# Up projections of two feed-forward stages as seven block products over 1024 rows, with streamed weights

## The diff under test

Two 512-row halves of a block of 1024 rows, `H` and `G`, and the two 512-wide halves of the width are the two sides of a 2x2 block product with the 2x2 blocks of `w1` and `w3` of one column block f. The product is formed by seven block products instead of eight, after Strassen and Winograd. Four blocks of 1024 rows take the place of eight chunks of 512. One column block f of one block of rows is a unit, `n`.

- PE does seven products of four matmuls per unit, into three pairs of banks `X`, `Y`, `Z` (`pe_unit`). The third (`pe_p3`) is put into the unit that follows.
- Sums of the moving side: `dve_sums` makes `S` and overwrites half of `G`, once per block of rows, for every second row tile.
- Sums of the weight side: for each unit GpSimd makes four of the seven stationary operands in bf16 from fp32 (`pool_prep`), ScalarE casts the other three (`act_prep`), into a ring of three. SP loads each f's fp32 weights, 1 MB, into one of two staging buffers (`sp_load_w`), again for every block of rows.
- Results: ScalarE copies the first product out (`v1`), VectorE forms `u2`, `r7`, `c12`, `c22`, `c21` and the two products with the Silus (`dve_unit`).
- `w2` is still loaded once per stage on GpSimd's queue, one DMA in each of the units 2 to 13 of the first block (in C: after attention's last rows are stored).
- Eight rows are normed and turned ahead of a block, in the order 0, 4, 1, 5, 2, 6, 3, 7. In stage A all eight are loaded first, ahead of the weights but one; in C this lies in attention's last chunk, and so do the first two units' weight sums (there VectorE casts in ScalarE's place).
- In attention keys and buffers get other places, K of chunk 2 is loaded later, and chunk 6's output projection is done within 6 tenths of the last chunk instead of 7. SP's first loads for B wait for `p3` and `m2` of the last unit of A.

The core of the diff (the rest is places in the SBUF, names of semaphores and the same steps under new row numbers):

```diff
-                for k in range(8):
-                    ins = mm(e, self.pa[n % 2][:, :], self.w13(f, 0, k), self.hT[:, k, :], k == 0, k == 7)
-                ins.then_inc(F.pa, 1)
-                if n >= 2:
-                    e.wait_ge(F.aT, n - 1)
-                for k in range(8):
-                    ins = mm(e, self.pb[n % 2][:, :], self.w13(f, 1, k), self.hT[:, k, :], k == 0, k == 7)
...
+    def pe_product(self, e, out, n, block, moving, first):
+        rg = self.ring[(n - self.n0) % 3]
+        for k in range(4):
+            ins = e.matmul(out[n % 2][:, :], lhsT=rg[:, block, k, :], rhs=moving[:, k, :], start=first and k == 0,
+                           stop=k == 3, skip_group_check=True)
+        return ins
...
+    def pe_unit(self, e, n, f, i):
...
+        e.wait_ge(F.wc, 2 * n + 2)
+        if n >= 2:
+            e.wait_ge(F.m2, n - 1)
+        self.pe_product(e, self.X, n, 0, self.H[:, 0:4, :], True).then_inc(F.p1, 1)
...
+        e.wait_ge(F.wt, 3 * n + 3)
+        if n >= 2:
+            e.wait_ge(F.m1, n - 1)
+        self.pe_product(e, self.Y, n, 5, self.S[:, 1, :, :], True).then_inc(F.p6, 1)
+        if f > 0:
+            self.pe_p3(e, n - 1)
+        if n >= 2:
+            e.wait_ge(F.sil2, n - 1)
...
+        self.pe_product(e, self.Z, n, 4, self.G[:, 0:4, :], True).then_inc(F.p7, 1)
+        e.wait_ge(F.v1, n + 1)
+        self.pe_product(e, self.X, n, 1, self.H[:, 4:8, :], False).then_inc(F.p2, 1)
+        e.wait_ge(F.u2, n + 1)
+        self.pe_product(e, self.Y, n, 3, self.S[:, 0, :, :], False).then_inc(F.p5, 1)
+        e.wait_ge(F.r7, n + 1)
+        self.pe_product(e, self.Z, n, 6, self.G[:, 4:8, :], False).then_inc(F.p4, 1)
...
+    def sp_load_w(self, e, n):
...
+        if nl >= 2:
+            e.wait_ge(self.F.wc, 2 * (n - 1))
+            e.wait_ge(self.F.wt, 3 * (n - 1))
+        e.dma_start(out=self.stg[nl % 2][:, :, :, :], in_=self.w13d[:, nl % NFF, :, :, :]).then_inc(self.s_w[nl % 2], 16)
...
+    def pool_prep(self, e, n):
...
+        e.wait_ge(self.s_w[nl % 2], self.w_base + 16 * (nl // 2 + 1))
+        if nl >= 3:
+            e.wait_ge(self.F.p3, n - 2)
+        e.tensor_tensor(out=rg[:, 3:5, :, :], in0=st[:, 1, :, :].rearrange("p (m k) f -> p m k f", m=2), in1=st[:, :, 0:4, :],
+                        op=ALU.subtract).then_inc(self.F.wt, 1)
+        e.wait_ge(self.F.wt, 3 * n + 1)
+        e.tensor_tensor(out=rg[:, 5, :, :], in0=rg[:, 4, :, :], in1=st[:, 0, 0:4, :], op=ALU.add).then_inc(self.F.wt, 1)
+        e.wait_ge(self.F.wt, 3 * n + 2)
+        e.tensor_tensor(out=rg[:, 6, :, :], in0=st[:, 0, 4:8, :], in1=rg[:, 5, :, :], op=ALU.subtract).then_inc(self.F.wt, 1)
...
         for i in range(self.i0, self.i0 + 4):
             for f in range(NFF):
                 n = i * NFF + f
+                e.wait_ge(F.p1, n + 1)
...
+                e.activation(out=self.v1[n % 2][:, :], in_=self.X[n % 2][:, :], func=AF.Copy).then_inc(F.v1, 1)
+                if f > 0:
+                    self.act_sil2(e, n - 1)
+                self.act_prep(e, n + 2)
+                e.wait_ge(F.p2, n + 1)
...
+                e.activation(out=self.sil[0][n % 2][:, :], in_=self.X[n % 2][:, :], func=AF.Silu).then_inc(F.sil1, 1)
```

More of the change, by code:

```diff
@@ L138, in banks @@
+        self.Y = [ps("Y%d" % i, [128, 512], F32) for i in range(2)]
+        self.Z = [ps("Z%d" % i, [128, 512], F32) for i in range(2)]
+        if not self.p:
             self.tp = [ps("tp%d" % i, [128, 8, 128], BF16) for i in range(2)]
[L139 to L174, removed]
+    def w2(self, h, f):
+        if self.p and h == 1 and f >= 16:
+            return self.W2t[1][1][:, f - 16, :]
+        return self.W2t[h][0][:, f, :]
@@ new lines, in pool_body @@
+        for i in range(self.i0, self.i0 + 4):
+            b, nxt = 8 * (i - self.i0), not self.last_block(i)
+            for f in range(NFF):
+                self.pool_prep(e, NFF * i + f + 2)
+                if b == 0 and 2 <= f < 14:
+                    self.pool_w2(e, f - 2)
+                if f in (14, 16) and nxt:
+                    self.pool_norm(e, b + 8 + (f - 14) // 2)
+            if nxt:
+                self.pool_norm(e, b + 10)
+                self.pool_norm(e, b + 11)
+            for s in range(8):
+                if self.p:
+                    self.pool_fin(e, b + s)
+                if s < 4 and nxt:
+                    self.pool_norm(e, b + 12 + s)
@@ L325, in act_fin @@
+    def act_fin(self, e, gl, before):
+        e.wait_ge(self.F.xadd, 2 * (self.g0 + gl) + 2)
+        e.wait_ge(self.F.sq, self.g0 + before)
         if gl > 0:
@@ L328, in act_fin, with act_sil2 @@
                      accum_out=self.ssq2[:, gl:gl + 1]).then_inc(self.s_sq2, 1)
+    def act_sil2(self, e, n):
+        e.wait_ge(self.F.c21, n + 1)
+        if n >= 2:
+            e.wait_ge(self.F.m2, n - 1)
+        e.activation(out=self.sil[1][n % 2][:, :], in_=self.Z[n % 2][:, :], func=AF.Silu).then_inc(self.F.sil2, 1)
     def act_body(self, e):
         F = self.F
-        for i in range(self.i0, self.i0 + NCH):
+        for i in range(self.i0, self.i0 + 4):
+            b, nxt = 8 * (i - self.i0), not self.last_block(i)
@@ L588, in pool_first @@
     def pool_first(self, e, before):
-        last = NFF * (NCH - 1)
-        e.wait_ge(before.F.pb, last + 11)
+        e.wait_ge(before.F.p3, 88)
         for i in range(4):
```

582 lines of the change are left out of this document (355 added, 227 removed).

## What the kernel has to compute

```python
def swiglu(h, w1, w3, w2):
    return (jax.nn.silu(h @ w1) * (h @ w3)) @ w2

x = x + 0.5 * swiglu(rmsnorm(x, ffn1_norm_g[l]), ffn1_w1[l], ffn1_w3[l], ffn1_w2[l])
x = x + hybrid_mixer(rmsnorm(x, mix_norm_g[l]), ...)
x = x + 0.5 * swiglu(rmsnorm(x, ffn2_norm_g[l]), ffn2_w1[l], ffn2_w3[l], ffn2_w2[l])
return rmsnorm(x, final_norm_g)
```

## Where the time went without the edit

| | |
|---|---|
| time before, median of 3 runs | 2905.18 us (2903.36 to 2926.41) |
| profiled execution, slowest core (core 3) | span 2907.1 us |
| spans of the 8 cores in it | 2892.4 to 2907.1 us |
| mean granted TensorE clock by core | 0.982 to 0.989 |
| PE busy | 2759.6 us, 95% |
| VectorE, ScalarE, GpSimd busy | 31%, 35%, 12% |
| DMA | 235.70 MB moved, mean 81 GB/s |

### Its profile

How to read it: one execution, slowest core, us unless ns; L and a number is a source line. 1 busy time by engine, 2 the same in 40 slices (tenths; PEclk the granted TensorE clock), 3 DMA queues, 4 the chain that set the end, 5 groups by cost and what they waited for, 6 DMA issues and landing times.

```text
span 2907.1 us, 46608 instructions; the slowest of 8 cores (2892.4 to 2907.1 us)
## 1 busy us (share of the span) xinstructions
PE 2759.6 (95%) x17224; PEld 1353.1 (47%) x17224; DVE 913.2 (31%) x1415; ACT 1006.9 (35%) x1410; POOL 349.8 (12%) x533
## 2 busy tenths in 40 slices
PE   5999999999998999998899999888999999999998
PEld 2444444444444444445555555543444444444443
DVE  1212222222121478874322211221222323323222
ACT  1110211201102254545789999941121121121211
POOL 3000000000000334442110000030000100000000
PEclk9999999999999999997999999998999999999999
DMA  9822022020114344345422111159402202012011
GB/s 189 138 87 87 4 84 75 13 87 30 58 59 96 94 141 132 107 110 163 133 91 75 45 53 59 67 113 191 109 6 82 80 8 87 30 59 87 10 49 51
DMA packets 95179, 235.70 MB, mean 81 GB/s; under 512 B 10736, under 2 KB 46192, under 8 KB 94448
## 3 DMA queue, kind: packets, MB, share of 16 engines
q1 hardware_dynamic: 80720, 192.79, 20.1%
q0 software_dynamic: 14240, 39.93, 8.6%
HBM read 204.59 MB, written 68.03 MB: 94 GB/s over the span
## 4 chain that ended last, share of the span: by engine, by line
PE 76%; ACT 7%; issue 5%; DVE 4%; DMA 4%; POOL 4%; another core or an unknown queue 0%; DVEq 0%; ACTq 0%; POOLq 0%; SPq 0%
PE C_py L33 11%; PE A_py L33 10%; PE C_pa L33 10%; PE C_pb L33 10%; PE A_pa L33 10%; PE A_pb L33 10%; ACT D_PT L1214 7%; PE D_pS L33 6%; PE B_pP L33 3%; PE D_pO L33 2%; PE D_pY L33 2%; DMA C_W13b<-f2w 2%; DMA A_W<-f1w 1%; POOL B_gr L612 1%; DVE D_xres L1265 1%
## 5 line engine op out<-in xcount | busy, mean ns | idle before, releaser
L1214 ACT ACTIVATE D_PT<-D_pS 128x1024 bf16<-128x1024 f32 x576 | 516.9, 950 | 88.4 <-PE D_pS L33 80.7
L33 PE MATMUL D_pS<-D_qc,D_K 70*128 70x512 bf16 (+3 forms) x1152 | 340.3, 370 | 46.1 <-ACT D_PT L1214 38.8
L338 ACT ACTIVATE A_sil<-A_pa 128x512 f32<-128x512 f32 x176 | 105.2, 598 | 777.4 <-PE A_pa L33 777.4
L33 PE MATMUL A_pa<-A_hT,A_W 128*128 128x512 bf16 x1408 | 336.1, 382 | 16.7 <-DMA A_W<-f1w 15.1
L33 PE MATMUL A_pb<-A_hT,A_W 128*128 128x512 bf16 x1408 | 333.9, 380 | 0.0
L33 PE MATMUL A_py<-A_W2h,A_aT 128*128 128x512 bf16 x1408 | 312.2, 380 | 0.0
L377 DVE TENSOR_TENSOR A_aT<-A_sil,A_pb 128x512 bf16<-128x512 f32 x176 | 121.1, 688 | 499.4 <-PE A_pb L33 499.4
L338 ACT ACTIVATE C_sil<-C_pa 128x512 f32<-128x512 f32 x176 | 105.0, 596 | 475.0 <-PE C_pa L33 475.0
L33 PEld LDWEIGHTS D_pO<-D_V,D_PT 128*128 128x128 bf16 x4224 | 205.3, 99 | 113.0 <-issue 7.8
L33 PE MATMUL C_pa<-C_hT,C_W13b 128*128 128x512 bf16 x960 | 230.1, 383 | 10.2 <-DMA C_W13b<-f2w 10.2
L33 PE MATMUL C_py<-C_W2h,C_aTa 128*128 128x512 bf16 x1024 | 234.2, 382 | 5.3 <-DMA C_W2h<-f2w 5.3
(11 more groups left out here) (131 smaller groups left out, 2576.9 us busy)
## 6 DMA issues: line engine op xcount, KB each, us to landing
A_xin<-x SPq DMA_DIRECT2D x32, 512.0 KB, 7.9
A_xres<-x SPq DMA_DIRECT2D x32, 512.0 KB, 3.4
x1s<-A_xres SPq DMA_DIRECT2D x32, 512.0 KB, 3.0
B_xin<-x1s SPq DMA_DIRECT2D x32, 512.0 KB, 6.9
D_xres<-x1s SPq DMA_DIRECT2D x32, 512.0 KB, 3.5
x2s<-D_xres SPq DMA_DIRECT2D x32, 512.0 KB, 2.7
C_xin<-x2s SPq DMA_DIRECT2D x32, 512.0 KB, 6.4
C_xres<-x2s SPq DMA_DIRECT2D x32, 512.0 KB, 3.7
```

The lines of the kernel that those rows point to most:

```text
L33: return e.matmul(out, lhsT=lhsT, rhs=rhs, start=first, stop=last)
L338: e.activation(out=self.sil[n % 2][:, :], in_=self.pa[n % 2][:, :], func=AF.Silu).then_inc(F.sil, 1)
L1214: e.activation(out=self.PT[n % 3][:, 0:width], in_=self.pS[n % 2][:, 0:width], func=AF.Exp).then_inc(self.s_P, 1)
```

## Forecast, written ahead of the run

PE's matmul pace was taken to bound the kernel: 2907.1 - 152 (matmuls) - 9 (A's start) - 23 (C's start) - 10 (A to B) + 8 (attention) + 18 (leftover) = 2739, or 2737 us at the runs' median; range 2690 to 2870.

## Measured

Faster: a run takes 5.2% less time than it did.

The changed kernel is faster: the ratio of its time to that of the kernel before is 0.9484, 95% interval 0.9427 to 0.9541. Of the 2905.18 us that stood on record before, that makes 2755, where the forecast was 2737; the executions of the changed kernel behind that ratio took 2760.8 to 2769.3. The profiled execution has a span of 2764.0 us (core 4; the eight cores 2739.9 to 2764.0), 143.1 less than the 2907.1 of before.

What follows compares the result with a forecast made beforehand.

Steps and rivals of the forecast that it cites:

- 152 us from the matmuls: PE, all 176 units: 28 matmuls instead of 32, 704 fewer at 0.2158 us, 152 us off the time.
- VectorE fits, 0.15 us spare: VectorE's seven operations take 4.3 to 4.8 us a unit; second Silu product to next first product has 0.15 us spare.
- The leftover of 18 us: Every unit: 0.1 us for handshake waits, 18 us in all, also covering row norms and final scalings between units.
- GpSimd 5.4 us, binds above 6.04: GpSimd's three sums per unit take 5.4 us (bounds 1.8 and 7.6), hidden unless above PE's 6.04.
- Weight stream: SP's 1 MB weight load per unit through two staging buffers: loop of 10.8 us against 12.08, so it holds.
- 10 us per stage for w2 in the first block: First block of each stage: GpSimd's twelve w2 loads slow the weight loop to 14.7 us, costing 10 us per stage.
- First product 2 us later than 22.70: Stage A's start: eight rows normed and turned before the first product instead of four, 2 us later than 22.70.
- C's start, 23 gained: Stage C's start: weights asked for and prepared during attention; loss 10 + 2 for the old 34.9, 23 us gained.
- Attention +8 (4 to 15): Attention's last chunk: four more row norms, row sums and two weight preparations cost 8 us, between 4 and 15.
- the unit held at 6.3 to 6.9: Rival, every unit: handshake, norms or late weights hold it at 6.3 to 6.9 us, total 2765 to 2871; chance 0.20.
- GpSimd's: Rivals, GpSimd's sums per unit: at 7.1 us no change, 2906 (chance 0.06); at 7.6 slower, 2994 (chance 0.12).
- the stream costs nothing: Rival, weight stream and stage edges: no stream cost and edges gain all they lost, 2691 us; no separate chance given.

Runs made afterwards that it cites:

- e10: The changed kernel with product 7 made twice in every unit of both stages, 32 matmuls a unit again; 2894.13 us.
- e9: The changed kernel with one more VectorE multiply per unit of stage A, one input in PSUM; steady blocks of A 220.5 us, 212.5 without it.
- e6: The changed kernel with one more GpSimd sum of 512 columns per unit of stage A; steady blocks of A 216.9, 217.3 and 214.6 us.
- e7: The changed kernel with one more GpSimd sum of 1024 columns per unit of stage A; steady blocks of A 240.1, 238.9 and 236.3 us.
- e5: As e1, but GpSimd begins the first unit's weight sums only when VectorE has made the block's row sums; 2764.23 us.
- e1: The changed kernel with stage A's eight row loads and norms ahead of the first weights and weight sums; 2763.97 us.

## Afterwards

### Why the prediction was right, and where it was not

The sign, the mechanism of the gain and the range held. The profiled execution has 2764.0 where the sum had 2739: 29 us too little was put down for A's start (41.1 lost, 12 forecast), 5 for attention, and 7 too much as leftover (11.1 for 18); the rest is within 2.

- **152 us from the matmuls**: right. 19.0 us per block in A's steady blocks; e10 gives each unit back its 0.863. PE's busy time is 2610.6, not the 2590 that was put down as a sign; 2759.6 less 152 is 2608.
- **VectorE fits, 0.15 us spare**: right in kind. The operations take 0.68 to 0.70, the tightest place is where it was put; e9 measures 0.24 spare.
- **The leftover of 18 us**: wrong. Steady blocks of A lose nothing, norms included. What C's later blocks lose, 11.1, is the order of SP's queue, which the prediction did not look at: it priced how long a weight load takes, and not what it stands behind.
- **GpSimd 5.4 us, binds above 6.04**: right, mis-sized by a tenth: 4.93. The estimate of 4.6 from the figure of the Trainium skill (GPSIMD Engine Reference, Performance versus the Vector engine) came close: the three operations' busy time is 4.70. e6 and e7 show the bound.
- **Weight stream**: the loop of 10.8 us is right in steady blocks (a load lands after 4.9). **10 us per stage for w2 in the first block**: mis-sized, 21.5 in A and 12.8 in C, for the price left out the residual rows and rows to norm that come through the same DMA engines, and took GpSimd as the one that a late load holds up, where ScalarE's casts held PE's product 3.
- **First product 2 us later than 22.70**: this is the step that failed; it was 19.6 later. The prediction said that only norms and block sums of rows would collide with GpSimd, and gave that no price. From 16 to 38 us GpSimd makes three units' sums, and VectorE's operations with SBUF inputs wait for the one in progress; e5 shows 10.2 us gone with GpSimd silent (32.77 for e1's 42.95). What stays is VectorE's own row after row, which eight rows and their sums lengthen. By the down projection only 3.3 of the 10.2 are left: in e5 most of the gain goes to late sums and late weights in the block behind.
- **A to B, 10 of 11.2**: the down projection starts at 834.55 and B at 913.38, 78.8 us, nothing lost.
- **C's start, 23 gained**: 12.8 lost of 34.9, 22 gained. That this is near the forecast's 12 is partly luck: spreading w2, to which it gave 10, took 5.6 off, and the residual rows, which it left out, 3.9.
- **Attention +8 (4 to 15)**: 12.8 in that execution; 962.5 to 970.7 us in eleven other runs for 957.45 before, 5 to 13. Right in the range.
- **Rivals**: the unit held at 6.3 to 6.9 did not happen; the thin handshake and the late weights that were to cause it are there, the one just short of binding, the other in the first blocks and in C's later ones. GpSimd's did not, and e7 shows that it would have at 7.43 us. That the stream costs nothing did not come true either: 21.5 and 12.8 us went in the first blocks.

### What to carry to other kernels

Count what the removed matmuls leave to the other engines per unit, in the units of the pace that is to be kept, and find the tightest handshake; if all fit, the gain is the matmul count. Then look for what shares a resource at the edges: VectorE operations with SBUF inputs beside a GpSimd operation, one-time loads beside a stream with two buffers, a load that stands in a queue behind one that waits for a store, and a result that stands in an engine's queue behind work that waits for a load. Expect that a start made earlier gains nothing if the stream behind it is already the limit.

### What was not expected of the hardware

A VectorE sum of 128x512 with two SBUF inputs took 0.42 us alone and 2.39 to 2.58 beside a GpSimd sum of 2.34 to 2.52; a row scaling with one SBUF tensor, 0.75 and up to 2.82. With one PSUM operand the same engine kept its 0.68 to 0.70 beside the same GpSimd work. GpSimd made sums of 1024 columns in 2.37 us and of 512 in 1.16. Where PE waited 10.46 us in A's first block, the granted clock was 0.83 from 120 to 150 us, after 1.00 from 100 to 120, and 1.00 again from 150 on.
